# A decoder trunk on eight cores: the first six weight panels by contraction chunk

**Trace summary.** How to read it: one execution, slowest core, us unless ns; L and a number is a source line. 1 busy time by engine, 2 the same in 40 slices (tenths; PEclk the granted TensorE clock), 3 DMA queues, 4 the chain that set the end, 5 groups by cost and what they waited for, 6 DMA issues and landing times.

```text
span 580.5 us, 8782 instructions; the slowest of 8 cores (579.4 to 580.5 us)
## 1 busy us (share of the span) xinstructions
PE 568.2 (98%) x3432; PEld 528.3 (91%) x3432; DVE 404.7 (70%) x562; ACT 294.3 (51%) x415; POOL 48.6 (8%) x59
## 2 busy tenths in 40 slices
PE   7999999999999999999999999999999999999995
PEld 6899999999999999999999999979998887888884
DVE  4998556567786666666444444598778758999983
ACT  4623222224455555554333333375667658878871
POOL 5200000015200000000011111170000000000001
PEclk8999999999999999999999999999999999999998
DMA  8964334344544544545445544489966548999971
GB/s 230 337 199 130 110 109 118 130 122 157 155 140 149 156 147 146 145 146 149 147 154 152 158 149 145 145 256 330 340 187 184 178 146 234 328 345 326 317 262 36
DMA packets 31289, 108.75 MB, mean 187 GB/s; under 512 B 3600, under 2 KB 5136, under 8 KB 31248
## 3 DMA queue, kind: packets, MB, share of 16 engines
q1 hardware_dynamic: 31248, 108.19, 59.7%
HBM read 107.66 MB, written 0.52 MB: 186 GB/s over the span
## 4 chain that ended last, share of the span: by engine, by line
PE 94%; DVE 4%; DMA 1%; ACT 0%; SPq 0%; issue 0%; DVEq 0%; ACTq 0%
PE bank L463 21%; PE bank L466 21%; PE bank L462 21%; PE bank L471 7%; PE bank L473 7%; PE bank L472 7%; PE bank L642 2%; DMA w_raw<-weights 1%; DVE xn_lo L1004 1%; PE bank L644 1%; DVE w_lo L1000 1%; PE score_banks L604 1%; PE bank L696 1%; PE turn_banks L616 1%; DVE w_lo L1034 1%; PE bank L664 1%
## 5 line engine op out<-in xcount | busy, mean ns | idle before, releaser
L1000 DVE TENSOR_TENSOR w_lo<-w_raw,w_hi 128x1024 fp32r<-128x1024 f32 x173 | 210.9, 1239 | 31.3 <-ACT w_hi L786 28.9
L786 ACT CAST w_hi<-w_raw 128x1024 fp32r<-128x1024 f32 x173 | 175.7, 1044 | 27.2 <-PE bank L466 21.1
L462 PE MATMUL bank<-xn_hi,w_hi 128*128 128x320 f32 (+1 forms) x432 | 140.7, 326 | 0.0
L466 PE MATMUL bank<-xn_lo,w_hi 128*128 128x320 f32 (+1 forms) x432 | 140.5, 325 | 0.0
L463 PE MATMUL bank<-xn_hi,w_lo 128*128 128x320 f32 (+1 forms) x432 | 140.1, 324 | 0.0
L466 PE MATMUL bank<-z_lo,w_hi 128*128 128x320 f32 x320 | 98.9, 309 | 0.0
L462 PE MATMUL bank<-z_hi,w_hi 128*128 128x320 f32 x320 | 98.9, 309 | 0.0
L463 PE MATMUL bank<-z_hi,w_lo 128*128 128x320 f32 x320 | 98.9, 309 | 0.0
L462 PEld LDWEIGHTS bank<-xn_hi,w_hi 128*128 128x128 f32 x432 | 81.7, 189 | 2.2 <-issue 0.2
L463 PEld LDWEIGHTS bank<-xn_hi,w_lo 128*128 128x128 f32 x432 | 81.5, 189 | 2.2 <-issue 0.2
L466 PEld LDWEIGHTS bank<-xn_lo,w_hi 128*128 128x128 f32 x432 | 81.1, 188 | 1.8
(11 more groups left out here) (200 smaller groups left out, 838.3 us busy)
## 6 DMA issues: line engine op xcount, KB each, us to landing
w_raw<-weights SPq DMA_DIRECT2D x173, 512.0 KB, 3.6
h_raw<-weights SPq DMA_DIRECT2D x15, 512.0 KB, 8.1
xq_raw<-weights SPq DMA_DIRECT2D x10, 512.0 KB, 8.5
h<-x_t SPq DMA_DIRECT2D x8, 225.0 KB, 7.8
w_raw<-weights SPq DMA_DIRECT2D x4, 256.0 KB, 7.9
gfin<-gain_final SPq DMA_DIRECT2D x1, 512.0 KB, 13.2
out_q<-final SPq DMA_DIRECT2D x2, 192.0 KB, 2.4
far_dist<-dist SPq DMA_DIRECT2D x1, 320.0 KB, 7.8
```

Source lines behind the costliest of these rows:

```text
L462: pe.matmul(out, w_hi[:, hi_slot(p), w], hi[:, k, cols], start=begins, stop=False)
L466: mm = pe.matmul(out, w_hi[:, hi_slot(p), w], lo[:, k, cols], start=False, stop=ends)
L786: act.copy(w_hi[:, hi_slot(p), :], panel_raw(p)).then_inc(hi_done, 1)
L1000: dve.tensor_tensor(panel_lo(p), panel_raw(p), w_hi[:, hi_slot(p), :].bitcast(F32), ALU.subtract).then_inc(lo_done, 1)
```

**Old kernel.**

| what | value |
|---|---|
| time, median of 3 | 582.59 us (582.44 to 583.2) |
| the profiled execution: span of its slowest core | 580.5 us (all cores 579.4 to 580.5) |
| mean granted TensorE clock, die 0 and die 1 | 0.993, 0.993 |
| busy: TensorE, VectorE, ScalarE, GpSimd | 98%, 70%, 51%, 8% of the span |
| chain that ended last, by engine | PE 94%, DVE 4%, DMA 1% |
| the low part of a whole panel on VectorE, mean of 173 | 1239 ns |
| HBM read | 107.66 MB, 186 GB/s over the span |

**Task.**

```python
def rmsnorm(x, g):
    return x * lax.rsqrt(jnp.mean(x * x, axis=-1, keepdims=True) + EPS) * g

def short_conv_mixer(h, w_in, conv_w, w_out):
    b, c, u = jnp.split(h @ w_in, 3, axis=-1)          # w_in: 1024 x 3072
    up = jnp.pad(c * u, ((0, 0), (CONV_WIDTH - 1, 0), (0, 0)))
    conv = sum(conv_w[k] * up[:, CONV_WIDTH - 1 - k: CONV_WIDTH - 1 - k + S] for k in range(CONV_WIDTH))
    return (b * conv) @ w_out

# layer 0
h = h + short_conv_mixer(rmsnorm(h, norm_mix[0]), w_a_in[0], conv_w[0], w_a_out[0])
h = h + jnp.square(jax.nn.relu(rmsnorm(h, norm_mlp[0]) @ w_up[0])) @ w_down[0]
# layer 1: the same with dilated attention (w_q, w_kv, w_o) as its mixer; then a last rmsnorm
```

**Change tried.** The first six panels no longer arrive as panels. They are stored as eight slabs of 128 x 768, one contraction chunk of all six panels each, and arrive in turn with the eight chunks of x. ScalarE and VectorE split slab by slab, and TensorE adds chunk by chunk into six PSUM banks (two score banks and four rotating ones). The last chunk is done panel by panel. The seventh panel goes to a seventh bank (`turn_banks`), and the rotation starts with the eighth. The sums of squares are moved behind the sixth slab, VectorE's and ScalarE's split of the ninth panel is put behind and around the inverse root, and the ring's work ahead is 9 panels where it was 7. There are 14 warm-up matmuls where there were 12. The core of the diff:

```diff
+FIRST = 6
+SLAB = FIRST * P
 EARLY = 2
-WARM_UP = 12
+WARM_UP = 14
 X_POOL = KC - 3
-AHEAD = HI_RING + 1
+AHEAD = FIRST + 3
+SQUARES_AFTER_SLAB = KC - 3
...
         def bank(u):
+            if u == FIRST:
+                return turn_banks[:, 0:HALF]
             return score_banks[:, u * HALF:(u + 1) * HALF] if u < EARLY else banks[u % BANKS]
...
-            load_half(0, 0, half_ready)
             sp.dma_start(cst[:, :], consts).then_inc(cst_ready, 16)
-            load_x(range(2))
-            load_half(1, 0, half_ready)
-            load_x(range(2, KC // 2))
-            for p in range(EARLY):
-                load_half(p, 1, raw_ready)
-            load_x(range(KC // 2, KC))
-            for p in range(EARLY, RAW_RING):
+            for k in range(KC):
+                load_x(range(k, k + 1))
+                sp.dma_start(first_raw[:, k, :], first[k]).then_inc(slab_ready[k], 16)
+            for p in range(FIRST, RAW_RING):
                 load(p)
...
-            for c in range(0, KC, 2):
-                for n in range(EARLY):
-                    if c == 0:
-                        pe.wait_ge(half_lo, n + 1)
-                    if c == KC // 2:
-                        pe.wait_ge(lo_done, n + 1)
-                    mm = weights_still(IN0 + n, bank(U_IN + n)[:, 0:COLS], xn_hi, xn_lo, range(c, c + 2),
-                                       slice(0, COLS), first=c == 0, last=c == KC - 2, hi_ready=xhi_done,
-                                       ready=xn_ready, w0=c)
-                    if c == KC - 2:
-                        mm.then_inc(panel_done, 1)
-            for n in range(EARLY, 3 * KC):
+            for k in range(KC - 1):
+                pe.wait_ge(xhi_done, k + 1)
+                pe.wait_ge(slab_hi, k + 1)
+                for n in range(FIRST):
+                    pe.matmul(bank(U_IN + n)[:, 0:first_width(n)], first_hi[:, k, n * P:(n + 1) * P],
+                              xn_hi[:, k, 0:first_width(n)], start=k == 0, stop=False)
+                pe.wait_ge(slab_lo, k + 1)
+                for n in range(FIRST):
+                    pe.matmul(bank(U_IN + n)[:, 0:first_width(n)], first_lo[:, k, n * P:(n + 1) * P],
+                              xn_hi[:, k, 0:first_width(n)], start=False, stop=False)
+                pe.wait_ge(xn_ready, k + 1)
+                for n in range(FIRST):
+                    mm = pe.matmul(bank(U_IN + n)[:, 0:first_width(n)], first_hi[:, k, n * P:(n + 1) * P],
+                                   xn_lo[:, k, 0:first_width(n)], start=False, stop=False)
+                mm.then_inc(slab_done, 1)
+                if k == SQUARES_AFTER_SLAB:
+                    sums_of_squares(0)
+            k = KC - 1
...
+            for n in range(FIRST):
...
+                pe.matmul(out, first_hi[:, k, w], xn_hi[:, k, cols], start=False, stop=False)
+                pe.matmul(out, first_lo[:, k, w], xn_hi[:, k, cols], start=False, stop=False)
+                mm = pe.matmul(out, first_hi[:, k, w], xn_lo[:, k, cols], start=False, stop=True)
+                mm.then_inc(panel_done, 1)
+            for n in range(FIRST, 3 * KC):
                 p, u, width = IN0 + n, U_IN + n, MAIN if n % 3 == 2 else COLS
-                pe.wait_ge(lo_done, p + 1)
-                if u - BANKS >= EARLY:
+                pe.wait_ge(lo_done, p - FIRST + 1)
+                if u > FIRST:
                     pe.wait_ge(*freed(u - BANKS))
                 weights_still(p, bank(u)[:, 0:width], xn_hi, xn_lo, range(KC), slice(0, width)).then_inc(panel_done, 1)
-                if n == EARLY:
-                    sums_of_squares(0)
...
# ScalarE
+            for k in range(KC):
+                act.wait_ge(x_ready[k], 16)
+                gained(xn_hi[:, k, :], h[:, k, :], MIX0, k).then_inc(xhi_done, 1)
+                act.wait_ge(slab_ready[k], 16)
+                act.copy(first_hi[:, k, :], first_raw[:, k, :]).then_inc(slab_hi, 1)
             for n, to in enumerate((tmp2, rstd, rstd2)):
-                if n:
-                    hi_part(EARLY + n - 1)
                 act.activation(to[:, :], h[:, X_POOL + n, :], ACT.Square).then_inc(x_squares_act, 1)
-            for p in range(2 * EARLY, AHEAD):
+            for p in range(FIRST, AHEAD - 1):
                 hi_part(p)
             act.wait_ge(sq_ready, 1)
             root(0, rstd, COLS)
+            hi_part(AHEAD - 1)
...
# VectorE
+            for k in range(KC):
+                dve.wait_ge(slab_hi, k + 1)
+                dve.tensor_tensor(first_lo[:, k, :], first_raw[:, k, :], first_hi[:, k, :].bitcast(F32),
+                                  ALU.subtract).then_inc(slab_lo, 1)
+                dve.wait_ge(xhi_done, k + 1)
+                gained_lo(xn_lo[:, k, :], h[:, k, :], MIX0, k, xn_hi[:, k, :]).then_inc(xn_ready, 1)
             for n, more in enumerate((rstd, rstd2)):
-                lo_part(EARLY + n)
                 dve.wait_ge(x_squares_act, n + 2)
                 step(dve.tensor_tensor(tmp2[:, :], tmp2[:, :], more[:, :], ALU.add))
             dve.wait_ge(x_squares, 1)
             dve.tensor_tensor(sq_sum[:, :], sq_sum[:, :], tmp2[:, :], ALU.add).then_inc(sq_ready, 1)
-            for p in range(2 * EARLY, AHEAD):
+            for p in range(FIRST, AHEAD - 1):
                 lo_part(p)
             inverse_rms(0)
+            lo_part(AHEAD - 1)
```

More of the change, by code:

```diff
@@ L113 @@
 U_DOWN1 = U_UP1 + UP1_TILES
+FIRST = 6
+SLAB = FIRST * P
+assert FIRST == HI_RING
 EARLY = 2
-WARM_UP = 12
+WARM_UP = 14
 X_POOL = KC - 3
-AHEAD = HI_RING + 1
+AHEAD = FIRST + 3
+SQUARES_AFTER_SLAB = KC - 3
 MIX0, GMLP0, GKV, MIX1, GMLP1 = (n * KC for n in range(5))
@@ L188, in add, with slabs_under, yoco_core @@
         return 1
-def yoco_core(nc, x_t, weights, consts, dist, gain_final, ident, out_q):
+def slabs_under(p):
+    return -(-(p + 1) * PANEL // SLAB)
+def yoco_core(nc, x_t, first, weights, consts, dist, gain_final, ident, out_q):
     ctx = ExitStack()
@@ L219, in yoco_core @@
         w_lo, at = place("w_lo", [RAW_RING, PANEL], F32R, ring_area)
+        first_raw, _ = place("first_raw", [KC, SLAB], F32, ring_area)
+        first_lo, _ = place("first_lo", [KC, SLAB], F32R, ring_area)
+        first_hi, _ = place("first_hi", [KC, SLAB], F32R, at)
         w_hi, at = place("w_hi", [HI_RING, PANEL], F32R, at)
@@ L303, in sem @@
             return ctx.enter_context(nc.semaphore(name))
-        half_ready = [sem(f"half_ready{n}") for n in range(EARLY)]
-        half_hi, half_lo = sem("half_hi"), sem("half_lo")
+        slab_ready = [sem(f"slab_ready{k}") for k in range(KC)]
+        slab_hi, slab_lo, slab_done = sem("slab_hi"), sem("slab_lo"), sem("slab_done")
         raw_ready = [sem(f"raw_ready{n}") for n in range(PLACES)]
@@ L369, in landed @@
             place, _, uses = places[p]
-            return raw_ready[place], 16 * uses
+            return raw_ready[place], 16 * (uses - 1 if place < FIRST else uses)
         def hi_slot(p):
@@ L412, in load @@
                     sp.wait_ge(panel_done, before + 1)
-                sp.dma_start(panel_raw(p), weights[p]).then_inc(raw_ready[place], 16)
+                sp.dma_start(panel_raw(p), weights[p - FIRST]).then_inc(raw_ready[place], 16)
             def load_x(chunks):
@@ L417, in load_x @@
                     sp.dma_start(h[:, k, :], x_t[k]).then_inc(x_ready[k], 16)
-            def load_half(p, half, ready):
-                cols = slice(half * HALF, (half + 1) * HALF)
-                sp.dma_start(panel_raw(p)[:, cols], weights[p][:, cols]).then_inc(ready[p], 16)
-            load_half(0, 0, half_ready)
             sp.dma_start(cst[:, :], consts).then_inc(cst_ready, 16)
-            load_x(range(2))
-            load_half(1, 0, half_ready)
-            load_x(range(2, KC // 2))
-            for p in range(EARLY):
-                load_half(p, 1, raw_ready)
-            load_x(range(KC // 2, KC))
-            for p in range(EARLY, RAW_RING):
+            for k in range(KC):
+                load_x(range(k, k + 1))
+                sp.dma_start(first_raw[:, k, :], first[k]).then_inc(slab_ready[k], 16)
+            for p in range(FIRST, RAW_RING):
                 load(p)
-                if p == LOOK:
-                    sp.dma_start(idn[:, :], ident).then_inc(idn_ready, 16)
+            sp.dma_start(idn[:, :], ident).then_inc(idn_ready, 16)
             for p in range(RAW_RING, N_PANELS):
@@ L520, in _, with first_width @@
-            for n in range(EARLY, 3 * KC):
+            def first_width(n):
+                return MAIN if n % 3 == 2 else COLS
+            for k in range(KC - 1):
[15 more added lines that the diff above has]
+                    sums_of_squares(0)
@@ new lines, in _ @@
+            k = KC - 1
+            pe.wait_ge(slab_lo, KC)
+            pe.wait_ge(xn_ready, KC)
+            for n in range(FIRST):
+                out, w, cols = bank(U_IN + n)[:, 0:first_width(n)], slice(n * P, (n + 1) * P), slice(0, first_width(n))
```

(34 more changed lines are left out.)

**Estimate beforehand.** TensorE was taken to set the end, only its start being shortenable: six slabs to 29.5 us, root at 31, panel 7's bank at 44.9, plus 13.4 to 58.3 against 59.9; 1.6 us gained gives 580.9 us, range 579.0 to 583.6.

**Outcome.** New time over old: 1.0232, so slower.

| what | before | changed |
|---|---|---|
| time, median of 4 | 582.52 us (582.4 to 583.2) | 596.94 us (595.76 to 597.64) |
| ratio, 95% interval | 1 | 1.0232 [1.0215, 1.0248] |
| the profiled execution: span of its slowest core | 580.5 us | 594.0 us (all cores 578.5 to 594.0) |

What follows compares the result with a forecast made beforehand.

Steps and rivals of the forecast that it cites:

- The step that failed first: Start to end of kernel: panel 9 ends at 58.3 us against 59.9, so 1.6 us are gained, giving 580.9 us.
- the rival for slower: First three slabs: TensorE's gaps bring half clock, the sixth slab and all behind slip 3 us, 584.0 us; slower 0.20.
- the term of 13.4 us for panels 7 to 9: After the wait for panel 7's bank: panels 7 to 9 take 13.4 us on TensorE and end at 58.3.
- 3 us wait: Ahead of panel 7: TensorE, done with panel 6 at 42 us, idles 3 us until the bank is free.
- 58.3 forecast: End of panel 9, the tenth panel: forecast at 58.3 us, against 59.9 before.
- the inverse root at 31 us: After the slabs: six slabs end at 29.5 us, the sums and root come 1.4 later, at 31.
- the start of panel 7 at 44.9: After the inverse root and second group's first eviction on VectorE: the bank that panel 7 needs is free at 44.9 us.
- less than half of the earlier start reaches the end: From the first slabs to panel 9's end: 1.6 us gained, less than half of what the earlier start gives.
- VectorE's 3.2 us for a slab and its x chunk: Slab phase beside GpSimd's squares: VectorE takes 2.2 us plus 1.0 for x, 3.2 a slab, about TensorE's own 3.3.

**Why the prediction was wrong: its sum had TensorE at full clock throughout.**

The prediction was 580.9 us, with 579.0 to 583.6 as range, and 0.57 on faster; measured were 596.94 us against 582.52.

**The main cause.** In all four timed executions one pair of cores or more had a mean granted TensorE clock of 0.944 to 0.948. In the profiled one this was cores 2 and 3, at 0.81 from 13 to 173 us: they ended at 593.3 and 594.0 us, cores 0, 1, 4, 5 and 6 of the same execution at 581.4 to 582.0. Core 2 fell 12.1 us behind core 0 by 173 us and made up nothing later, and the slowest core is the time. When the unchanged kernel was run again, 6 of 11 executions had no such pair and took 582.8 to 583.9 us, a ratio of 1.0005 [0.9994, 1.0016] to the kernel before; the 5 others took 595.3 to 597.5. So without the lowered pair the change is worth nothing that can be measured, and the 2.3% is the lowered pair.

**Whether the change brings it.** By counting, yes: 12 of 22 executions of the changed kernel had just this, none of 58 of the kernel before, which when it is lowered at all (9 of 58) is so on more cores or for longer, at 614 us and more. What in the change brings it is only in part known. With the same slabs begun at 21 us in place of 8 there was none in 8 executions, while the changed kernel had 8 in 18 on the same chips. That points to TensorE being dense from about 8 us on, but does not show it: it could be chance about once in 30 times, and the late start changes more than the moment: by then GpSimd's squares are over and five slabs lie ready. Neither the full clock at the start (slabs begun at half rate without warm-up: 3 of 10) nor GpSimd's five squares (1 of 10 with one square left) is needed. Which current or limit of the chip acts is not shown by any of these runs. The Trainium skill, "TensorE: Matmul & The Clock Gate", section "Seeing it yourself", tells of a current limiter that takes a whole die to 13/16 of the full clock, 81.2%, once three of its cores run dense matmuls. The level agrees with the 0.81 here, and one execution of the kernel before had the four cores of a die at means of 0.810 to 0.813 (651.0 us). That a limiter takes the whole die, and lasts as long as the load, does not fit the pair: it fell alone of its die's four cores, came back after 160 us with TensorE as busy as before, and the kernel before kept all eight cores at a mean of 0.99 in 49 of 58 executions.

**The step that failed first** was the one that carries the gain from the start to the end of the kernel: the sum stops at the end of panel 9 (the tenth of the first projection) and takes for granted that TensorE does everything behind it at the old pace, so that 1.6 us gained there are 1.6 us of the time. A clock of 0.81 stood at nothing in it, and on the slowest cores it cost 12 us between 13 and 173 us. No row of the kernel before that the prediction went by shows such a level.

A lowered clock was reckoned with only as the rival for slower: gaps between the first slabs bring half clock, everything slips 3 us, 584.0 us. Two cores of eight did fall to 0.50 there, cores 1 and 5 at about 9 to 12 us, but not by such gaps: core 7 had them (TensorE busy for 0.63 us of the one from 9 to 10) and stayed at 1.00. Cores 1 and 5 had stood idle for 1.9 to 2.3 us ahead of their first slab, and so had core 3, for 2.4 us, without falling; what brings it stays open. It put their panel 7 at 46.0 us in place of 44.6, and yet they ended with the other free cores, at 581.6 and 581.8 us.

**The second step that failed** was the term of 13.4 us for panels 7 to 9, which has TensorE at full pace behind its 3 us wait. The wait (for the bank that VectorE frees with its first evictions) was forecast at 3 us and measured at 3.11, but its price is not the wait alone: behind it five of the eight cores fell to 0.50 for 3 to 7 us. On core 0 the three panels took 16.3 us, and it ended at 581.4 us where it had 580.3. Where a core did not fall, it gained what was forecast: core 7 did the three panels in 13.6 us, ended panel 9 at 58.24 us (58.3 forecast, 59.85 before), and the kernel at 578.5 us where it had 580.5. From 44 to 50 us core 0 did 15 matmuls at 0.50, core 7 27 at 1.00. With the wait half filled by matmuls of ones six cores of eight kept 1.00, the cores ended at 578.4 to 580.0 us, and the ratio became 0.9987 [0.9976, 0.9998]: the mechanism gives a gain, if a small one, once the clock is kept.

**What was right.** On the core whose clock kept still: the inverse root at 31 us (30.65), the start of panel 7 at 44.9 (44.60), and that less than half of the earlier start reaches the end (panel 6 ended 5.0 us earlier, panel 9 1.6), since the bank of panel 7 waits for VectorE's inverse root and its first group. VectorE's 3.2 us for a slab and its x chunk beside GpSimd (3.27 measured) came out by luck: the slab's subtraction was put at 2.2 us and took 1.70, the x chunk at 1.0 and took 1.57. The 1.0 was a mean of four, of which two ran behind GpSimd's last square (at 19.1 us of the kernel before), in 0.68 us each.

**What to carry to other kernels.**

An earlier start is worth what the next wait lets through: here the seventh panel ended 5.0 us earlier, and 3.1 us of that went to waiting for the bank that VectorE freed after the inverse root. Price a new idle stretch of TensorE with the clock behind it as well (here 2.7 us, 16.3 against 13.6 for the next three panels), and where it can't be removed, fill it: filled by half, it left six cores of eight at full clock, where unfilled one or two kept it in each profiled execution. And read spans and granted clock core by core before explaining a difference: here, between the two profiled executions, six cores had moved by 2 us at most, and two cores by 14.

**What was not expected of the hardware.**

- A granted clock of 0.81, on both cores of a pair at once, for 160 us, then back to 1.00 in the midst of the same stage; with one such stretch a core's mean is 0.947 and it ends 12 us later. In every other execution with a lowered clock the two cores of a pair had the same mean to within 0.004.
- VectorE's 768-wide subtraction took 0.95 us with GpSimd idle and 1.70 us beside GpSimd's squares; with four of the five squares left out it took 0.96 us from the first slab on, and yet panel 7 began only 0.85 us earlier on the core compared (44.04 against 44.89 us), since it waits for the inverse root and the first group, and the ratio to the kernel before was 0.9996 [0.9986, 1.0006].
- Without warm-up matmuls the record of the granted clock says 1.00 at 8 us, while two matmuls take 1.09 us there and 0.57 us at 12.4 us: ahead of its first change the recorded clock was not to be trusted here.
